# One block for all stages of a decoder layer, and the own-token units of the mixing projection moved among the last third of the first FFN's out-projection

### What does this kernel compute?

```python
h = _layer_norm(ALPHA * h + 0.5 * _swiglu(h, ffn1_w_in, ffn1_w_out), ln1_g, ln1_b)      # stage 1: ffn1
# _token_mix:
z = h @ w_in                                  # attention q | k | v, HGRN2 q | f | i | g, two gates
... three groups of dilated window attention, merged ...    # stage 2: attention
... HGRN2 scan: q = silu(qh), f = lb + (1 - lb) * sigmoid(fh), o_t = q_t S_t ...   # stage 3: HGRN
h = _layer_norm(ALPHA * h + (g_att * y_att + g_hgrn * y_hgrn) @ w_o, ln2_g, ln2_b)
h = _layer_norm(ALPHA * h + 0.5 * _swiglu(h, ffn2_w_in, ffn2_w_out), ln3_g, ln3_b)      # tail
h = h + sigmoid(h @ w_pg) * (p @ w_pp)
```

### What does the change do?

- ffn1, attention, HGRN and the tail are in one block; semaphore waits stand in the place of the meetings of engines.
- Out units and fill units are one list of 86 steps: 52 out units, 13 pairs of an out unit and a fill unit, the last out unit (of 66), 7 fill units.
- The raw ring of these steps has 10 slots in place of 4.
- The layer norm has three groups (tiles 0 to 3, 4 and 5, 6 and 7) in place of two. The turns of tiles 4 and 5 stand at steps 57 to 71, those of 6 and 7 all behind the last step; the attention begins with the first halves (keys 0 to 511) of its first two units.
- In the HGRN stage VectorE splits units 1 to 3 first, the sigmoid `q_sig` comes later on ScalarE, and the turn of `q` stands at stage 1 in place of 0.

```diff
-EARLY = 1
+EARLY = 2
+MORE_OUT = 6
+RAW_RING = RAW_SLOTS + MORE_OUT
...
+    def load_step(self, sp, at, unit):
+
+        if at >= RAW_RING:
+            sp.wait_ge(self.ready, at - RAW_RING + 1 + RAW_SLOTS)
+        place, arrived, _ = self.raw_place(FIRST_UNIT + at)
+        sp.dma_start(place, self.dram[unit, :, :]).then_inc(arrived, 16)
...
-LN_TILES = ((0, 4), (4, 8))
-LN_PARTS = 2 * KT
-LN_BANKS = (1, 3) * (KT // 2) + (1, 3, 0, 2, 4, 5, 1, 3)
+LN_TILES = ((0, 4), (4, 6), (6, 8))
+LN_BANKS = (1, 3) * KT + (3, 3, 4, 4, 5, 5, 7, 7)
...
-def fill_schedule():
-
-
-    order = []
-    after = {2: [("statistics", 6)], 3: [("statistics", 7), ("moments", 1)], 4: [("scales", 1)],
-             5: [("row", 7), ("row", 4)], 6: [("row", 5)], 7: [("row", 6)]}
-    for n in range(FILL_UNITS):
-        order.append(("unit", n))
-        order += after.get(n, [])
-        part = LN_PARTS // 2 + n - 9
-        if n in (9, 11, 13, 15):
-            order += [("turn", part), ("turn", part + 1)]
-        if n in (10, 12, 14, 16):
-            order += [("spread", part - 1), ("spread", part)]
-    return order
-
+MIXED_FROM, MIXED = 52, 13
+STEPS = [("out", n) for n in range(MIXED_FROM)]
+for n in range(MIXED):
+    STEPS += [("out", MIXED_FROM + n), ("fill", n)]
+STEPS += [("out", n) for n in range(MIXED_FROM + MIXED, OUT_UNITS)] + [("fill", n) for n in range(MIXED, FILL_UNITS)]
...
+STATISTICS = {26: 0, 28: 1, 30: 2, 32: 3, 47: 4, 48: 5, 81: 6, 82: 7}
+MOMENTS = {32: 0, 48: 1, 82: 2}
+DEVIATIONS = {34: 0, 50: 1, 85: 2}
+SCALES = {35: 0, 51: 1, 83: 2}
+ROWS = {36: 0, 37: 1, 38: 2, 39: 3, 53: 4, 54: 5, 86: 6}
+TURNED_AT = {0: range(40, 48), 1: (57, 59, 61, 63, 65, 67, 69, 71), 2: KT * (len(STEPS) - 1,)}
...
-            pe.wait_ge(K.const_ready, 16)
-            for n in range(OUT_UNITS):
+            def out_step(at, n):
                 q, f = divmod(n, FT)
-                W.wait(pe, FIRST_UNIT, n)
...
+            pe.wait_ge(K.const_ready, 16)
+            for at, (what, n) in enumerate(STEPS):
+                W.wait(pe, FIRST_UNIT, at)
+                (out_step if what == "out" else fill_step)(at, n)
+                for part in TURNS_AT.get(at, []):
+                    if part >= LN_SHARED and LN_BANKS[part] in FILL_BANKS:
+                        pe.wait_ge(fill_free, len(FILL_BLOCKS) - 1)
+                    L.turn(pe, part)
...
     for i in range(PAIRS + 1):
         first, second = 2 * i - 2, 2 * i - 1
+        if i == 0:
+
+            units, halves = [], spans(KEY_SLOTS[2])
+            for step, (x, n) in enumerate(((0, 0), (1, 0), (0, 1), (1, 1))):
+                if n == 0:
+                    units.append(next_unit())
+                kind, g = PAIR_UNITS[x]
+                add(Piece(units[x], kind, (i, g), *halves[n]))
+                if step:
+                    turn("q", step - 1)
...
-        block = ctx.enter_context(nc.Block())
+        block = K.block
...
+                if p.kind == "k" and p.index == (0, 2) and p.first:
+                    for low in K.low_ready:
+                        pe.wait_ge(low, len(LN_TILES) * KT // 2)
...
-        if (stage, x) == (0, 4):
+        if (stage, x) == (1, 1):
             turn("q", None)
...
-            act.activation(q_sig, q_tok, ACT.Sigmoid).then_inc(q_sig_made, 1)
...
+                    if (x[0].kind, x[0].index, x[0].first) == ("f", 0, 0):
+                        act.activation(q_sig, q_tok, ACT.Sigmoid).then_inc(q_sig_made, 1)
...
+            for n in range(EARLY, SLOTS):
+                W.split_lo(dve, HGRN_BASE, n)
             dve.memset(zero[:, :], 0.0).then_inc(setup.sem, 1)
...
-            for n in range(EARLY, SLOTS):
-                W.split_lo(dve, HGRN_BASE, n)
```

More of the change, by code:

```diff
@@ L95, in __init__, with raw_place, load @@
         self.used = ctx.enter_context(nc.semaphore("w_used"))
-    def load(self, sp, base, j, unit=None, given=None):
+    def raw_place(self, u):
+        at = u - FIRST_UNIT
+        if u >= ATT_BASE:
+            s, use = u % RAW_SLOTS, RAW_BEFORE + STEP_USES + (u - ATT_BASE) // RAW_SLOTS
+        elif at % RAW_RING < RAW_SLOTS:
+            s, use = (FIRST_UNIT + at % RAW_RING) % RAW_SLOTS, RAW_BEFORE + at // RAW_RING
+        else:
+            s, use = at % RAW_RING - RAW_SLOTS, at // RAW_RING
+            return self.out_raw[:, s, :], self.out_raw_ready[s], use + 1
+        return self.raw[:, s, :], self.raw_ready[s], use + 1
+    def load(self, sp, base, j, given=None):
         u = base + j
         sp.wait_ge(self.ready, u - FIRST_UNIT + 1)
-        place, arrived = self.raw[:, u % RAW_SLOTS, :], self.raw_ready[u % RAW_SLOTS]
+        place, arrived, _ = self.raw_place(u)
         if given is None:
-            sp.dma_start(place, self.dram[u if unit is None else unit, :, :]).then_inc(arrived, 16)
+            sp.dma_start(place, self.dram[u, :, :]).then_inc(arrived, 16)
         else:
             sp.dma_start(place.rearrange("p (h n) -> p h n", h=given.shape[1]), given).then_inc(arrived, 16)
+    def load_step(self, sp, at, unit):
[3 more added lines that the diff above has]
+        sp.dma_start(place, self.dram[unit, :, :]).then_inc(arrived, 16)
     def arrived(self, act, u):
-        act.wait_ge(self.raw_ready[u % RAW_SLOTS], 16 * (RAW_BEFORE + (u - FIRST_UNIT) // RAW_SLOTS + 1))
+        _, arrived, loads = self.raw_place(u)
+        act.wait_ge(arrived, 16 * loads)
     def split_hi(self, act, base, j):
@@ L114, in split_hi @@
         act.wait_ge(self.used, u - FIRST_UNIT + 1)
-        act.activation(self.hi[:, ring_slot(u), :], self.raw[:, u % RAW_SLOTS, :], ACT.Copy).then_inc(self.hi_ready, 1)
+        act.activation(self.hi[:, ring_slot(u), :], self.raw_place(u)[0], ACT.Copy).then_inc(self.hi_ready, 1)
     def split_lo(self, dve, base, j):
@@ L119, in split_lo @@
         dve.wait_ge(self.hi_ready, u - FIRST_UNIT + 1)
[L120 removed]
+        dve.tensor_tensor(self.lo[:, ring_slot(u), :], self.raw_place(u)[0], self.hi[:, ring_slot(u), :].bitcast(F32),
                           ALU.subtract).then_inc(self.ready, 1)
@@ L199, in scales, with group @@
                                  ALU.mult, ALU.mult).then_inc(self.scale_ready, 1)
+    def group(self, t):
+        return [t < last for _, last in LN_TILES].index(True)
     def row_scalar(self, act, t):
         acc = self.K.acc
-        act.wait_ge(self.scale_ready, t // 4 + 1)
+        act.wait_ge(self.scale_ready, self.group(t) + 1)
         act.activation(acc[:, t, :], acc[:, t, :], ACT.Identity, bias=self.shift[:, t:t + 1],
@@ L214, in turn, with width, bank_cols @@
     def turn(self, pe, n):
-        K, half, k = self.K, n // KT, n % KT
+        K, (first, last), k = self.K, LN_TILES[n // KT], n % KT
         if k == 0:
[L218 to L222, removed]
+            pe.wait_ge(self.xn_ready, last)
+        if LN_BANKS[n] in LN_BANKS[:n] and (n < LN_SHARED or n % 2 == 0):
             before = max(x for x in range(n) if LN_BANKS[x] == LN_BANKS[n])
             pe.wait_ge(self.y_ready, before + 1)
-        for t in range(4 * half, 4 * half + 4):
-            ins = pe.transpose(K.ps[LN_BANKS[n]][:, (t % 4) * P:(t % 4 + 1) * P], K.acc[:, t, k * P:(k + 1) * P], K.ident[:, :])
+        for t in range(first, last):
+            at = self.bank_cols(n).start + (t - first) * P
+            ins = pe.transpose(K.ps[LN_BANKS[n]][:, at:at + P], K.acc[:, t, k * P:(k + 1) * P], K.ident[:, :])
         ins.then_inc(self.turned, 1)
     def part(self, n):
-        return (slice(None), n % KT, slice(n // KT * HALF, (n // KT + 1) * HALF))
+        first, last = LN_TILES[n // KT]
+        return (slice(None), n % KT, slice(first * P, last * P))
+    def width(self, n):
+        first, last = LN_TILES[n // KT]
+        return slice(0, (last - first) * P)
+    def bank_cols(self, n):
+        width = self.width(n).stop
+        first = width if n >= LN_SHARED and n % 2 else 0
+        return slice(first, first + width)
     def gained(self, n):
         k = n % KT
-        return self.y[:, n % 4, :], self.K.ps[LN_BANKS[n]][:, :], self.cols[:, 0, k:k + 1], self.cols[:, 1, k:k + 1]
+        return self.y[:, n % 4, self.width(n)], self.K.ps[LN_BANKS[n]][:, self.bank_cols(n)], self.cols[:, 0, k:k + 1], self.cols[:, 1, k:k + 1]
     def wait_gained(self, eng, n):
@@ L241, in wait_gained @@
             eng.wait_ge(self.low_ready[n % 2], n // 2 - 1)
-        eng.wait_ge(self.turned, n + 1)
+        eng.wait_ge(self.turned, n + 2 if n >= LN_SHARED and n % 2 == 0 else n + 1)
     def gain_scalar(self, act, n):
@@ L250, in high @@
         act.wait_ge(self.y_ready, n + 1)
-        act.activation(self.K.hT_hi[self.part(n)], self.y[:, n % 4, :], ACT.Copy).then_inc(self.high_ready, 1)
+        act.activation(self.K.hT_hi[self.part(n)], self.y[:, n % 4, self.width(n)], ACT.Copy).then_inc(self.high_ready, 1)
     def low(self, eng, n):
@@ L495, in g_cols, with g_place @@
             return slice(tiles[0] * P, (tiles[-1] + 1) * P)
+        def g_place(n):
```

(115 more changed lines are left out.)

78 lines of the change are left out of this document (37 added, 41 removed).

### Where does the old version spend its time?

How to read it: one execution, slowest core, us unless ns; L and a number is a source line. 1 busy time by engine, 2 the same in 40 slices (tenths; PEclk the granted TensorE clock), 3 DMA queues, 4 the chain that set the end, 5 groups by cost and what they waited for, 6 DMA issues and landing times. The chain is left out here.

```text
span 1367.3 us, 17274 instructions; the slowest of 8 cores (1363.4 to 1367.3 us)
## 1 busy us (share of the span) xinstructions
PE 1334.8 (98%) x6618; PEld 1110.3 (81%) x6618; DVE 714.5 (52%) x938; ACT 582.3 (43%) x864; POOL 375.1 (27%) x279
## 2 busy tenths in 40 slices
PE   8999999999999999999988999999899999989997
PEld 7888888888888888888866988988788888877886
DVE  5745444544445444668574324325443433279996
ACT  5433333333333233367574324223532121377884
POOL 0555556555663700002004323222032100020000
PEclk9999999999999999999999999999999999999999
DMA  7131222212224745687784213213411012389991
GB/s 221 58 123 59 81 93 93 89 52 92 93 93 146 239 139 148 179 232 220 253 245 152 78 47 108 67 43 123 151 46 47 32 47 93 125 285 327 337 327 76
DMA packets 65441, 186.60 MB, mean 136 GB/s; under 512 B 8016, under 2 KB 18128, under 8 KB 65232
## 3 DMA queue, kind: packets, MB, share of 16 engines
q1 hardware_dynamic: 65216, 181.31, 41.6%
q10 hardware_dynamic: 144, 4.19, 1.0%
HBM read 173.42 MB, written 12.06 MB: 136 GB/s over the span
## 5 line engine op out<-in xcount | busy, mean ns | idle before, releaser
L120 DVE TENSOR_TENSOR w_lo<-w_raw,w_hi 128x1024 fp32r<-128x1024 f32 x154 | 195.1, 1274 | 219.0 <-ACT w_hi L1157 124.5
L137 PE MATMUL bank<-w_hi,hT_hi 128*128 128x512 f32 x480 | 188.9, 394 | 0.0
L139 PE MATMUL bank<-w_hi,hT_lo 128*128 128x512 f32 x480 | 187.0, 390 | 0.0
L138 PE MATMUL bank<-w_lo,hT_hi 128*128 128x512 f32 x480 | 186.8, 389 | 0.0
L1219 PE MATMUL bank<-hT_hi,w_hi 128*128 128x512 f32 (+2 forms) x448 | 161.7, 361 | 3.4 <-PEq L351 2.7
L1219 PE MATMUL bank<-hT_lo,w_hi 128*128 128x512 f32 (+2 forms) x448 | 159.7, 356 | 0.0
L1219 PE MATMUL bank<-hT_hi,w_lo 128*128 128x512 f32 (+2 forms) x448 | 159.0, 355 | 0.0
L115 ACT ACTIVATE w_hi<-w_raw 128x1024 fp32r<-128x1024 f32 x87 | 91.6, 1057 | 87.1 <-DMA w_raw<-in_units 62.6
L139 PEld LDWEIGHTS bank<-w_hi,hT_lo 128*128 128x128 f32 x480 | 90.1, 188 | 19.0
L137 PEld LDWEIGHTS bank<-w_hi,hT_hi 128*128 128x128 f32 x480 | 90.2, 188 | 18.1 <-issue 0.2
L138 PEld LDWEIGHTS bank<-w_lo,hT_hi 128*128 128x128 f32 x480 | 90.2, 188 | 18.1
(11 more groups left out here) (367 smaller groups left out, 2800.1 us busy)
## 6 DMA issues: line engine op xcount, KB each, us to landing
w_raw<-in_units SPq DMA_DIRECT2D x218, 512.0 KB, 4.9
acc<-in_units SPq DMA_DIRECT2D x36, 512.0 KB, 16.7
more_raw<-in_units SPq DMA_DIRECT2D x36, 512.0 KB, 14.9
g_rows<-ffn_tiles SPq DMA_DIRECT2D x44, 256.0 KB, 3.5
ffn_lo_raw<-g_rows SPq DMA_DIRECT2D x22, 256.0 KB, 3.6
ffn_lo_raw<-g_rows SPq DMA_DIRECT2D x44, 128.0 KB, 4.3
acc<-in_x ACTq DMA_DIRECT2D x1, 4096.0 KB, 17.3
ffn_x<-in_xT SPq DMA_DIRECT2D x2, 1024.0 KB, 17.7
```

The lines of the kernel that those rows point to most:

```text
L120: dve.tensor_tensor(self.lo[:, ring_slot(u), :], self.raw[:, u % RAW_SLOTS, :], self.hi[:, ring_slot(u), :].bitcast(F32), ALU.subtract).th ...
L137: pe.matmul(out, s_hi, m_hi, start=start and x == 0, stop=False, skip_group_check=onto)
L138: pe.matmul(out, s_hi, m_lo, start=False, stop=False, skip_group_check=onto)
L139: last = pe.matmul(out, s_lo, m_hi, start=False, stop=stop and x == n - 1, skip_group_check=onto)
```

### How long did it take before?

| | |
|---|---|
| median of 3 | 1368.57 us (1368.17 to 1369.2) |
| the profiled execution | 1369.1 us, span 1367.3 us (cores 1363.4 to 1367.3) |
| TensorE (PE) busy | 1334.8 us, 98% |
| VectorE (DVE), ScalarE (ACT), GpSimd busy | 714.5, 582.3, 375.1 us |
| DMA | 186.60 MB, mean 136 GB/s |

### What happened to the run time?

Change in run time: -1.1%.

| | before | with the change |
|---|---|---|
| median | 1368.68 us | 1354.65 us |
| ratio | | 0.9892, 95% interval 0.9872 to 0.9911 |
| span of the profiled execution, slowest core | 1367.3 us (core 6) | 1351.2 us (core 2) |
| spans of the cores | 1363.4 to 1367.3 us | 1344.8 to 1351.2 us |

The kernel is 1.1% faster, 14.0 us by the medians. Forecast were 1353.5 us. The median with the change is over four executions, one of which took 1411.3 us with a granted clock of 0.94 to 0.96 on cores 4 to 7; the ratio goes by the other three, whose median is 1353.5 us.

A forecast was written before the change was run, and what follows sets the result against it. TensorE was taken to bound the kernel except at two places: 14.8 us lost becoming about 4.5, and 5.6 becoming about 1, sum to 15 us less, giving 1353.5 us, between 1348 and 1362.

The forecast's parts named there:

- The sum: Whole kernel: 14.8 us lost becomes about 4.5, and 5.6 at HGRN becomes about 1, together 15 us less.
- the first seam: Fill units behind the third pass and the end of their block: 14.8 us lost, about 4.5 left with the change.
- the 13.5 us that the forecast took as lost besides the clock: In the 44 us of the fill units: about 13.5 us lost to late low parts and the 2.7 us meeting.
- the 4 us of stall foreseen behind the last out unit: Behind the last out unit: some stall comes back, as work on tiles 6 and 7 outlasts seven fill units; 4 us.
- The chain behind the last out unit: Additions, statistics, scales and rows of tiles 6 and 7, with the low parts between them: about 12 to 14 us.
- 9.5 us of matmuls: Behind the last out unit: seven fill units give TensorE 9.5 us of work.
- the rate: Fill units: each asks for 512 KB every 1.35 us, while an out unit of the third pass gives 2.7 us.
- The meeting of the engines: End of the block behind the fill units: the engines meet there, 2.7 us.
- a low clock of 1.3 us: Behind the fill units: the clock stands at 0.67 for 4 us, costing another 1.3 us.
- HGRN, forecast as 5.6 us lost and 1 left: At 980 to 990 us: 19 of 44 matmuls run, 5.6 us lost; about 1 left with the change.
- The mechanism named: HGRN seam: TensorE loses 5.6 us behind a low part that VectorE makes late in its setup, at a clock of 0.66.
- The strongest way to the other side: Mixed pairs, 53 us: DMA engines at their limit, TensorE stalls, 20 us lost, 1374 us; slower had chance 0.04.

### Why was the prediction right, and where its steps missed?

**The cause of the outcome.** TensorE bounds the kernel, and it lost time at two seams: in the 44 us of the fill units and the meeting behind them, and at the beginning of HGRN. The change takes 9.6 us from the stretch between the first turn and the first attention matmul (114.7 to 105.1 us), 2.5 from attention and 5.4 from HGRN, and gives back 1.3 in the out-projection. By the medians 14.0 us are gained (1368.68 to 1354.65 us; ratio 0.9892, 0.9872 to 0.9911). The main part is the feed of the fill units, the 20 units that need the core's own tokens only: with neither the mixing nor the ten slots, in one block, that stretch took 113.1 us, 8.0 more than with the change, with TensorE 6.4 us in waits for low parts. That kernel, in which two orders of HGRN were put back too, took 1364.56 us beside 1370.02 of the kernel before.

**The sum was in part luck.** It was 15 us less: 10.3 at the first seam and 4.6 in HGRN. By the stretches 12.1 and 5.4 us were gained, 17.5 together. The time came out near the forecast because the out-projection, which the forecast left alone, got slower, by 1.3 us in the median of the cores and by 3.3 on the slowest.

**The first seam, forecast as 14.8 us lost and 4.5 left.** The size was nearly right: 12.1 us less, in the stretch and in attention, where 10.3 were forecast. Of the 13.5 us that the forecast took as lost besides the clock, 9.1 stand as waits in its rows (6.4 for low parts, 2.7 at the meeting); the rest was got by difference. Of the 4 us of stall foreseen behind the last out unit, 1.5 us of waits came:

```profile
710.39 0.50 PE L1246 MATMUL bank<-w_hi,hT_hi 128*128 128x512 f32 x1 [0.51 <-DVE w_lo L144]
712.99 0.50 PE L1246 MATMUL bank<-w_hi,hT_hi 128*128 128x512 f32 x1 [0.94 <-DVE w_lo L144]
```

These are TensorE's only waits between 615 and 740 us on that core (core 2), both behind VectorE's additions and statistics of tiles 6 and 7. The chain behind the last out unit was forecast at 12 to 14 us. It took 12.0: TensorE's first matmul behind the out-projection starts at 705.6 us, and the turns of the last two tiles start at 717.6, when GpSimd has normed its row. The chain's last two steps, DVE's shift and that row:

```profile
713.04 0.16 DVE L223 SCALAR_TENSOR_TENSOR ffn_shift<-ffn_mean_var,ffn_rstd 128x2 f32<-128x2 f32 x1
713.31 4.21 POOL L239 TENSOR_SCALAR acc<-acc,ffn_rstd,ffn_shift 128x1024 f32<-128x1024 f32 x1 [75.49 <-DVE ffn_shift L223]
```

Against it stood 9.5 us of matmuls, so about 2.5 us are left, not 4.

**The reason given for it was half right.** The forecast laid the waits on the rate: a fill unit asks for 512 KB every 1.35 us, an out unit every 2.7 us, and so mixing is needed. With both in place the stretch took 105.1 us; with the mixing alone undone 107.0 us, where a spell of 15 us at a clock of 0.81, which the chip of that run shows in other places too, is worth 2.8 by itself; with only the ten slots undone 105.1 to 105.7 us; with both undone 113.1 us. Each of the two nearly stands in for the other: units come ahead of time either as a store of ten or through a slower demand. That a single edit undone changes little didn't mean that it did nothing; only undoing both showed it.

**The meeting of the engines counts for more than its price in the kernel before.** The forecast took it at 2.7 us and a low clock of 1.3 us, as the kernel before showed; that is what the old schedule lost, but not what the new one would lose by it. With a block for each stage and all the rest of the change, TensorE stood 6.9 us at the first meeting and 1.2 at the second, the stretch took 112.2 us and attention about 2.5 us more. Late turns of the last two tiles pay only where the next stage can begin with what is ready; in separate blocks the kernel took 1469.2 us beside 1470.5 of the kernel before, and 1459.9 with one block and four slots, all on one chip, where the change itself wasn't run.

**HGRN, forecast as 5.6 us lost and 1 left.** Measured were 5.4 us less (93.4 to 88.0). The mechanism named, a low part that VectorE makes late in its setup, was right: TensorE's wait for it (4.0 us on the slowest core, 3.5 to 4.0 on all) and the clock of 0.66 behind it are both gone. But no single edit carries it. VectorE's splits put back behind its setup cost 0.0 us, three blocks 0.0, the early turn of q 0.9. Both orders put back in one block cost 2.6 us (90.6 us, with waits of 1.5 to 2.9 us for that low part). The other 2.8 us of the 5.4 came back in no run, and their cause stays open between two things. One is the meeting together with the old orders. The other is that a second HGRN unit is split in the attention stage (`EARLY` 2 in place of 1), which no run undid. The traces show it at work: ahead of the low part that TensorE waits for, VectorE splits three units behind its setup in the kernel before (first line, core 6), and two with both orders put back (second line, core 5), 1.1 us less.

```profile
979.13 3.50 DVE L120 TENSOR_TENSOR w_lo<-w_raw,w_hi 128x1024 fp32r<-128x1024 f32 x3
975.79 2.36 DVE L144 TENSOR_TENSOR w_lo<-w_raw,w_hi 128x1024 fp32r<-128x1024 f32 x2
```

**What the forecast left out: the out-projection got slower.** From the first out unit to the first turn every core took 171.3 to 171.6 us before, and 171.4 to 175.0 us with the change. Two loads of g, the gated rows that an out unit multiplies, come late, on core 2 (cores 0, 3 and 5 have neither wait and took 171.4 us):

```profile
467.96 0.47 PE L161 MATMUL bank<-w_hi,hT_hi 128*128 128x512 f32 x1 [1.40 <-DVE hT_lo L934]
496.90 0.47 PE L161 MATMUL bank<-w_hi,hT_hi 128*128 128x512 f32 x1 [1.50 <-DVE hT_lo L934]
```

The first is a load issued at 452 us behind a burst that fills the new slots, and taken up at 466 us. With the loads of g put between those of the extra slots the two cores read had no wait here, but 2.0 us each at about 500 us, and the stretch took 175.3 us. The second is of a load issued at 479 us and taken up at 495; in between fall most of the 17.6 us in which the 4 MB of x land, which the change moved from 435 to 476 us. These are the issues of 476 to 500 us on core 2, with KB and us to landing; in the same window before the change a load of g took 3.4 us:

```profile
acc<-in_x ACTq DMA_DIRECT2D x1, 4096.0 KB, 17.6
ffn_lo_raw<-g_rows SPq DMA_DIRECT2D x4, 256.0 KB, 11.7
```

With x loaded early again this wait was gone, but those ahead of it grew to 8.2 us together on one core, the stretch took 181.9 us and the kernel 1363.65 us. So the late load of x is the price of the ten slots, and the cheaper of the two. It costs a little by itself: with four slots and x late, four of eight cores wait 0.3 to 1.5 us for a load of g. The load of x and those of g are issued by different engines, and still the small ones became slower by 8 us. The Trainium skill, "DMA: Bandwidth & Descriptors", section "Queues, rings and completion order", says that each DMA engine takes turns between the queues it has work for, packet by packet; the trace agrees in that the load on the other queue slows those of g (3.4 against 11.7 us).

**The strongest way to the other side didn't come.** It had the DMA engines at their limit through the mixed pairs. They stood at 0.89 and 283 GB/s from 640 to 684 us, and TensorE ran 201 instructions there without a wait. The limit was met elsewhere, where the slots are first filled: a share of 0.82 to 1.02 in the windows of 5 us from 445 to 470 us.

### What carries over to other kernels?

A stage that runs short of data can be fed by a deeper ring or by mixing its units into a slower stage, and the two may replace each other: undo them together before a gain is put down to either. A change of one constant in a long diff is a change too, and wants its own run. A block boundary costs what the slowest engine still has to do there, so price it from the new schedule; work that is left to the end pays only if the next stage can begin without it. A deeper ring is filled in one burst, and the small loads that the running stage waits for come late behind it; large one-off loads belong outside of that burst. Placing the small loads between those of the extra slots didn't bring the time back here.

### What did the runs show of the hardware?

The load of 256 KB took 3.4 us in the median beside single loads of weights (before, 476 to 500 us), 11.8 us beside a burst of them on its own queue (with the change, core 2, 449 to 470 us), 11.7 us beside a 4 MB load from another engine's queue, and 13.1 us beside both. So a burst on the same queue holds a small load up as long as a large load on another.

After a stall of TensorE of 5.7 us the granted clock of a 10 us window was 0.72, after one of 6.9 us it was 0.59, after one of 2.0 us it was 0.91 over 20 us, while stalls of 1.4 and 1.5 us had windows of 1.00 behind them. Read in shorter windows, the clock behind these stalls is 0.50 and then 1.00, the two levels of 1.2 and 2.4 GHz; 0.72, 0.59 and 0.91 are means over both. These are the two levels with x early, core 6, behind the stall of 5.7 us:

```profile
478.00:480.00 2.00, 2.00 (x6) 1.52 (x6) 1.75 (x3) 1.57 (x3) 0.00 (x0) 0.50 1.04 397
483.00:485.00 2.00, 2.00 (x10) 1.68 (x9) 1.86 (x5) 0.61 (x1) 0.00 (x0) 1.00 0.00 0
```

The 0.81 with the mixing undone is another thing. It is 0.81 in each window of 1 us from 704 to 718 us on core 0, neither of the two levels:

```profile
710.00:711.00 1.00, 1.00 (x5) 0.86 (x4) 0.75 (x1) 0.99 (x1) 1.00 (x2) 0.81 0.00 0
```

The same level stands on the chip of that run in the kernel with four slots from 825 to 835 us, with no wait of TensorE since 740, and in spells all along on cores 4 to 7; that is where their mean of 0.9 comes from. The Trainium skill, "TensorE: Matmul & The Clock Gate", section "Part 1: The HAM clock gate", says that a throttled clock is the engine's resting state and that activity releases it; the trace agrees for the falls to 0.50, which lie right behind stalls of 2.0 to 6.9 us. The level of 0.81 is not explained by a stall, and its cause stays open.
